# Ordinary products of the identity placed in PE's waits between the stages of a two-block transformer kernel

## The chip, the core and the metric

The kernel runs on one core of a Trainium2 chip. The metric is the device time of one execution in microseconds (us). The program is launched once, with no arithmetic on the host. The engines are called PE (TensorE), ACT (ScalarE), DVE (VectorE), POOL (GpSimd) and SP (SyncE, which issues most transfers).

## What is computed

Two transformer blocks follow one another on a batch of one sequence of 256 tokens with 1,024 channels, all in float32. The reference, cut to its outline:

```python
# first block
mod = silu(c) @ w_ada + b_ada                       # shift, scale and gate rows
h = rms_norm(x, g_pre_mix) * (1 + sc_m) + sh_m
proj = h @ w_in                                      # q, k, v of two kinds of heads, forget gates
mix = concat(fox_attention(...), moba_attention(...))
x = x + gt_m * rms_norm(mix @ w_out, g_post_mix)
h = rms_norm(x, g_pre_ffn) * (1 + sc_f) + sh_f
y = moe_ffn(h, ...)                                  # 32 experts, top 4, a router ahead of them
x = x + gt_f * rms_norm(y, g_post_ffn)
# second block
x = x + 0.5 * swiglu(rms_norm_2(x, ffn1_norm), ...)  # hidden width 2816
x = x + hybrid_mixer(rms_norm_2(x, mix_norm), ...)   # Fourier branch and differential attention
x = x + 0.5 * swiglu(rms_norm_2(x, ffn2_norm), ...)
return rms_norm_2(x, final_norm)
```

## The kernel before, in words

Each engine has one program written out by hand, and the engines meet in semaphores. The activations stay on the chip. The weights are streamed in slabs of 4 MB (`ring`, four slots) and, for the experts, in parts of 2 MB over nine places. A slot or place is filled again when the last product that reads it has been counted, so a transfer's start can hang on PE.

The stages on PE, in order: the rows of the conditioning (`ada_rows`, L1079, 32-row products); `turn_norm(0)` and the projections of the first block (`unit_products`, through the helper `three`, L982 to L984); attention (`scores`, `mix`, `turn_pair`, with more `ada_rows`); the output projection (`tok_rows`); `turn_norm(1)`, the router and the ranks; 32 experts (L1241 to L1326); `norm(2)`, the first feed-forward network (`unit_products` through the helper `pair`, L988 and L990, then `down_products`); `norm(3)`, the second block's projections, the Fourier branch (L1413, L1421), the differential attention (`two_scores`, L1436 and L1439); its output projection; `norm(4)`, the second feed-forward network; and a last norm without PE.

Weights and activations of the large products are split into a high and a low part, each in a form that PE takes in one pass. ACT writes the high part (`weights_high`, L696, a helper through which nearly all of ACT's work runs) and DVE the low part (`weights_low`, L1517). A stage can't start before its normalised activations are there. For that the sum of squares, the root and the scaling run on ACT and DVE for each of two halves of 128 tokens (`XN`, L1570). PE transposes each half in `turn_norm` (L1055, 8 blocks of 128 x 128 each, waiting on `xn`); ACT and DVE then bring the transposed blocks back as high and low parts (`ht_pair`, L696 and L1505, the latter the low part for stages 2 to 4); and the first product of the next unit waits on `ht_low`, block by block (`fresh`). During these steps PE has nothing of its own to do.

The same happens ahead of the first projections (`ht_A`, `ht_D`, then `ht1_low`), ahead of the ranks of the router (`chosen`) and in the differential attention, where `two_scores(2)` waits on `diff_exp`.

Plain float32 products, as opposed to the split ones, appear in the trace as two records each (one product of L1450 is x2 in the rows).

Of the kernel before, what the change touches and what calls it, by code (L numbers as in the profile page):

```python
# [27 lines left out]
P = 128  # L28
# [4 lines left out]
HALF = 512  # L33
# [15 lines left out]
SLOTS = 4  # L49
SLAB = KT * D  # L50
PARTS = 9
PLACES = (0, 1, 2, 4, 5, 6, 7, 3, 8)
DVE_TURN, ACT_TURN = 8, 8
TWO_SIDED = [1, 2, 3, 4, 5, 6, 7, 8, 12, 16, 23, 32, 46, 64, 91]
# [32 lines left out]
def two_blocks(nc, a, const1, const2, out):  # L87
    with ExitStack() as ctx:
# [13 lines left out]
        def sem(name):  # L102
            if name not in sems:
                sems[name] = ctx.enter_context(nc.semaphore(name))
            return sems[name]

        PS = ctx.enter_context(nc.psum_tensor("PS", [P, 8, HALF], F32))
# [34 lines left out]
        ident = K1[:, :]  # L142
# [115 lines left out]
        for g in stream:  # L258
# [7 lines left out]
            if g == FF1:  # L266
                pre_uses = list(uses)
                uses = [n + len([u for u in range(6 * NE) if PLACES[u % PARTS] == 2 * k]) for k, n in enumerate(uses)]
            uses[slot] += 1
# [7 lines left out]
        def part_use(u):  # L277

            place = PLACES[u % PARTS]
            return place, 16 * (u // PARTS + 1 + (pre_uses[place // 2] if place % 2 == 0 and place < 2 * SLOTS else 0))  # L280

        def last_part(place):
            return max(u for u in range(6 * NE) if PLACES[u % PARTS] == place)

        def slab_view(g):
            s = slot_of[g]
            return ring[:, s * SLAB:(s + 1) * SLAB].rearrange("p (k n) -> p k n", k=KT)
# [39 lines left out]
        def piece_views(p):  # L327
            slab, kind, k0, n0 = pieces[p]
            nk, n = (KT, P) if kind == "T" else (2, HALF)
            o = D * (p % 4)  # L330
            high, low = (w[:, o:o + D].rearrange("p (k n) -> p k n", k=nk)
                         for w in ((WHf1, WLf1) if slab < MOE0 else (WHf, WLf)))
            return slab_view(slab)[:, k0:k0 + nk, n0:n0 + n], high, low
# [86 lines left out]
        for p, (slab, *_) in enumerate(pieces):  # L420
            release[slab] = (sem("split_low"), p + 1)
# [4 lines left out]
        slot_full = [sem(f"slot{s}_full") for s in range(SLOTS)]  # L426
        part_full = [slot_full[h // 2] if h % 2 == 0 and h < 2 * SLOTS else sem(f"part{h}_full") for h in range(PARTS)]

# [9 lines left out]
        def spare(e, c):  # L438

            return INL * (NE + 1) + 2 + (NCH - INL) * e + c - INL  # L440
# [10 lines left out]
        def slab_wait(eng, g):  # L451
            eng.wait_ge(slot_full[slot_of[g]], full_count[g])
# [22 lines left out]
        def load_count(eng, e):  # L475

            return eng.value_load(CNT[0:1, bass.ds(e + 1, 1)], min_val=0, max_val=T)
# [40 lines left out]
        def _(sp):  # L518
# [8 lines left out]
            def load_part(u):  # L527
                place = part_use(u)[0]
                if u >= PARTS:
                    v = u - PARTS  # L530
# [446 lines left out]
        def _(pe):  # L977
            mm = nc.tensor.matmul

            def three(out_, lhs, rhs, first, last, **kw):  # L980

                mm(out_, lhs[0], rhs[0], start=first, stop=False, **kw)  # L982
                mm(out_, lhs[0], rhs[1], start=False, stop=False, **kw)  # L983
                return mm(out_, lhs[1], rhs[0], start=False, stop=last, **kw)  # L984

            def pair(bank, high, low, k, first, last):
# [2 lines left out]
                   skip_group_check=True)  # L989
                return mm(PS[:, bank, 0:T], low, HT_PAIR[:, 0, k, :], start=False, stop=last, skip_group_check=True)  # L990

            def tok_rows(p, tt, parts, kt0, bank, first, last):
                _, high, low = piece_views(p)
                t0 = slice(tt * P, (tt + 1) * P)
                for k in range(2):
                    ins = three(PS[:, bank, :], [x[:, kt0 + k, t0] for x in parts], (high[:, k, :], low[:, k, :]),
                                first and k == 0, last and k == 1, skip_group_check=True)
                return ins
# [50 lines left out]
            def turn_norm(k):  # L1049

                for tt in range(TT):
                    pe.wait_ge(sem("xn"), TT * k + tt + 1)
                    for kt in range(KT):
                        o = (kt % 2) * T + tt * P
                        ins = nc.tensor.transpose(PS[:, kt // 2, o:o + P], XN[:, tt, kt * P:(kt + 1) * P], ident)  # L1055
                        if tt == 1 and kt % 2:
                            ins.then_inc(sem("norm_turned"), 1)

            def norm(k):
                turn_norm(k)  # L1060
                if k >= 2:
                    return
                pe.wait_ge(sem("ht_A"), 4 * (k + 1))
                pe.wait_ge(sem("ht_D"), 4 * (k + 1))

            def ada_rows(part):

                slab_wait(pe, ADA[part])
                if part:  # L1070
                    pe.wait_ge(sem("ada_row"), part)
                bank = ADA_BANK[part]
                w = slab_view(ADA[part])
                wide = part in (2, 5)
                mixed = w.rearrange("p k (j t i) -> p k j t i", j=KT, t=QUARTERS)
                for k in range(KT):
                    for t in range(QUARTERS):
                        dst = PS[CH * t:CH * (t + 1), bank, 0:QC]
                        ins = mm(dst if wide else dst.rearrange("p (j i) -> p j i", j=KT), COND[:, k:k + 1].to_broadcast([P, CH]),  # L1079
                                 w[:, k, t * QC:(t + 1) * QC] if wide else mixed[:, k, :, t, :], start=k == 0, stop=k == KT - 1)  # L1080
                ins.then_inc(sem("ada_rows_mm"), 1)
# [5 lines left out]
            mm(PS[0:8, 5, 0:T], RB1, OH, start=True, stop=True).then_inc(sem("opening_mm"), 1)  # L1087
            pe.wait_ge(sem("opening_D"), 3)
            turn_norm(0)
            for part in range(2):  # L1090
                ada_rows(part)
            pe.wait_ge(sem("ht_A"), 4)
            pe.wait_ge(sem("ht_D"), 4)

            def few_columns(bank, w):

                for k in range(KT):
                    t = k % QUARTERS
                    ins = mm(PS[CH * t:CH * (t + 1), bank, 0:T], w[:, k, :], HT[:, k, :], start=k < QUARTERS, stop=k >= QUARTERS)
                return ins  # L1100

            pe.wait_ge(sem("wf_in"), 32)
            few_columns(7, WF).then_inc(sem("f_part_mm"), 1)
            pe.wait_ge(sem("ht1_low"), 2)
            unit_products(m0[0], m0[0] + 4, (HTH1, HTL))
            pe.wait_ge(sem("f_part"), 1)
# [92 lines left out]
            for k in range(KT):  # L1199
                t = k % QUARTERS  # L1200
# [4 lines left out]
            def tokens(tt, h):  # L1205
                for k in range(4):
                    ins = nc.tensor.transpose(PS[:, 2 * tt + h, k * P:(k + 1) * P], HT[:, 4 * h + k, tt * P:(tt + 1) * P], ident)
                ins.then_inc(sem("htok_mm"), 1)
# [6 lines left out]
            tokens(0, 1)  # L1215
            tokens(1, 0)

            pe.wait_ge(sem("chosen"), 1)
            mm(PS[:, 5, 0:NE], TRI[:, 0, 0:P], MK[:, 0, :], start=True, stop=True)
            mm(PS[:, 5, NE:2 * NE], TRI[:, 0, P:T], MK[:, 0, :], start=True, stop=False)  # L1220
# [112 lines left out]
            n = load_count(pe, 0)  # L1333
# [5 lines left out]
            for tt in range(TT):  # L1339
                for h in range(2):  # L1340
                    r = slice(CH * (2 * tt + h), CH * (2 * tt + h + 1))
                    ins = mm(total(tt, h), GTT[r, tt * P:(tt + 1) * P], BDN[r, h * HALF:(h + 1) * HALF],
                             start=True, stop=False, skip_group_check=True)
            ins.then_inc(sem("biased"), 1)
            n_before = n_next = None
            for e in range(NE):
                b = e % 2
                n = load_count(pe, e) if e == 0 else n_next
# [23 lines left out]
            with crowded(pe):  # L1372
                to_spare(pe, ("first_half_mm", "gate_up_mm", "sgt_mm", "expert_down_mm"))
                here = [(lambda m: None, [2 * j, 2 * j + 1]) for j in range(3)]
                with pe.Fori(0, NE) as e:
                    pe.wait_ge(sem("spare_in"), e * 96 + 96)
                    pe.wait_ge(sem("esel"), e + NE + 2)
                    for c in range(INL, NCH):
                        n = spare(e, c)
# [61 lines left out]

            pe.wait_ge(sem("diff_ready"), 1)
            for t in range(8 + 3):
                if t < 8:
                    two_scores(t)
                if t >= 3:
                    s = t - 3
                    pe.wait_ge(sem("diff_turned_sb"), s + 1)
                    for kt in range(2):
                        ins = mm(PS[:, 4 + s % 2, (s // 2) * P:(s // 2 + 1) * P], PT2[:, s % 2, kt * P:(kt + 1) * P],  # L1450
                                 V2[:, kt, (s // 2) * P:(s // 2 + 1) * P], start=kt == 0, stop=kt == 1)
                    ins.then_inc(sem("diff_mixed"), 1)
                if 2 <= t < 10:
                    s = t - 2
                    pe.wait_ge(sem("diff_norm"), s + 1)
                    if s >= 2:
                        pe.wait_ge(sem("diff_turned_sb"), s - 1)
                    for kt in range(2):
                        ins = nc.tensor.transpose(PS[:, 6 + s % 2, kt * P:(kt + 1) * P],
                                                  PD[s % 3][:, 0, kt * P:(kt + 1) * P], ident)  # L1460
                    ins.then_inc(sem("diff_turned"), 1)
# [16 lines left out]
            for j in range(KT):  # L1478
                if j >= 4:
                    pe.wait_ge(sem("merged"), j - 3)  # L1480
                for br, src in enumerate((YT, OT)):
                    w = slab_view(WFA + br)
                    for k in range(4):
                        ins = mm(PS[:, 4 + j % 4, br * T:(br + 1) * T], w[:, k, j * P:(j + 1) * P], src[:, k, :],  # L1484
                                 start=k == 0, stop=k == 3)
# [539 lines left out]
```

## Time and profile before

| what | us |
|---|---|
| three runs, median | 1761.09 |
| three runs, lowest and highest | 1758.66, 1765.42 |
| the profiled execution, its own time | 1758.43 |
| span of the profiled execution, first to last instruction | 1756.3 |
| PE busy | 1477.8 (84%) |
| DVE busy, ACT busy | 737.5, 452.0 |
| mean granted TensorE clock, share of full speed | 0.940 |

The span is cut in the profile in 40 slices of 43.9 us. The granted clock stands in a row of its own (tenths of full speed, 9 being 90% or more), and each stretch asked of the trace gives its mean, where 1.00 is 2.4 GHz and 0.50 is 1.2 GHz. Instructions of PE in one stretch are given as a count, so that the speed of like work at the two levels can be compared.

### The profile page before, as it was taken

To read this page: it belongs to the slowest core of one execution; us is meant where nothing else is said; L and a number is where in the kernel's file an instruction comes from. 1 tells how busy PE (TensorE), PEld (TensorE's weight loads), DVE (VectorE), ACT (ScalarE), POOL (GpSimd) and SP (SyncE) were. 2 spreads that over 40 slices of the span, in tenths; PEclk is the share of its full clock that TensorE was granted. 3 is DMA by queue.
4 is the path that set the end of the run, shared out by engine and by line. 5 is a ranking of instruction groups with operands and counts; after the bars stand their busy time and mean duration, and the time that the engine had idled before them with its cause. 6 is when DMAs were issued, how large, how long until landed. Compare 5 with 4: busy or idle time off the path is not lost. (4 is left out here: it accounts for less than half of the span.)

```text
span 1756.3 us, 26063 instructions
## 1 busy us (share of the span) xinstructions
PE 1477.8 (84%) x10135; PEld 846.5 (48%) x10135; DVE 737.5 (42%) x1408; ACT 452.0 (26%) x860; POOL 24.4 (1%) x48
## 2 busy tenths in 40 slices
PE   3998788887798998679877666659999899989998
PEld 1986523322232332123221111128888768878886
DVE  4645433423242333224231312247774546457764
ACT  2434410000010011000000000035553436255553
POOL 2002000000000000000000000000000000000000
PEclk9999899999899999889998887879999899999999
DMA  9855889999999999999999999943464721144460
GB/s 352 314 207 212 373 354 426 426 425 424 426 425 426 426 414 412 424 426 427 426 425 424 425 426 426 423 195 121 176 231 178 291 97 49 63 189 192 153 255 25
DMA packets 68725, 549.33 MB, mean 313 GB/s; under 512 B 5969, under 2 KB 6746, under 8 KB 43962
## 3 DMA queue, kind: packets, MB, share of 16 engines
q1 hardware_dynamic: 66104, 542.67, 75.0%
q0 software_dynamic: 1744, 3.53, 0.7%
q8 instruction: 137, 2.24, 0.5%
q10 hardware_dynamic: 690, 0.48, 0.1%
q14 instruction: 50, 0.41, 0.1%
HBM read 545.59 MB, written 1.07 MB: 311 GB/s over the span
## 5 line engine op out<-in xcount | busy, mean ns | idle before, releaser
L1259 PE MATMUL PS<-ring,arena 128*32 128x512 f32 x2768 | 347.6, 641 | 91.0 <-DMA ring<-in_w_gate_up 87.1
L988 PE MATMUL PS<-ht_pair,weights_high 128*128 128x512 f32 x832 | 294.7, 399 | 3.2 <-DVE ht_pair L1505 2.8
L1517 DVE TENSOR_TENSOR weights_low<-ring,weights_high 128x1024 fp32r<-128x1024 f32 x204 | 247.5, 1220 | 108.4 <-ACT weights_high L696 108.4
L1863 DVE TENSOR_SCALAR arena<-PS 128x256 f32<-128x256 f32 x47 | 19.9, 423 | 527.3 <-PE PS L1259 527.3
L1259 PEld LDWEIGHTS PS<-ring,arena 128*32 128x32 f32 x2768 | 84.2, 114 | 324.3 <-issue 186.0
L696 ACT ACTIVATE weights_high<-ring 128x1024 fp32r<-128x1024 f32 x204 | 213.7, 1055 | 98.3 <-PE PS L984 94.3
L696 ACT ACTIVATE arena<-PS 128x256 f32<-128x256 f32 (+2 forms) x237 | 100.4, 430 | 523.9 <-PE PS L1316 342.1
L990 PE MATMUL PS<-ht_pair,weights_low 128*128 128x256 f32 x832 | 233.4, 281 | 0.0
L988 PEld LDWEIGHTS PS<-ht_pair,weights_high 128*128 128x128 f32 x832 | 158.3, 190 | 41.5 <-issue 4.3
L696 ACT ACTIVATE arena<-arena 128x256 f32<-128x256 f32 (+2 forms) x113 | 45.7, 405 | 456.1 <-DVE arena L1863 451.2
L990 PEld LDWEIGHTS PS<-ht_pair,weights_low 128*128 128x128 f32 x832 | 158.7, 191 | 0.0
L1316 PE MATMUL PS<-ring,arena 128*32 128x512 f32 x1264 | 145.7, 600 | 12.2 <-PEq L472 11.0
L1326 PE MATMUL PS<-arena 64*128 64x512 f32 x384 | 100.9, 659 | 12.2 <-PEq L472 11.4
L1316 PEld LDWEIGHTS PS<-ring,arena 128*32 128x32 f32 x1264 | 45.2, 110 | 111.6 <-issue 106.8
L1505 DVE SCALAR_TENSOR_TENSOR arena<-arena,vals 128x512 f32<-128x512 f32 x128 | 87.7, 747 | 4.4
L1241 PE MATMUL PS<-XN,arena 128*32 128x256 f32 x768 | 56.0, 427 | 21.7 <-ACTq L472 18.6
L1326 PEld LDWEIGHTS PS<-arena 64*128 64x128 f32 x384 | 40.6, 203 | 60.2 <-issue 58.4
L982 PE MATMUL PS<-weights_high,hidden_high 128*128 128x512 f32 x176 | 68.5, 389 | 0.0
L984 PE MATMUL PS<-weights_high,hidden_low 128*128 128x512 f32 x176 | 68.5, 389 | 0.0
L983 PE MATMUL PS<-weights_low,hidden_high 128*128 128x512 f32 x176 | 68.5, 389 | 0.0
L983 PE MATMUL PS<-ht_pair,weights_high 128*128 128x256 f32 x192 | 55.5, 289 | 0.0
L1540 DVE TENSOR_TENSOR arena<-PS,arena 128x256 f32<-128x256 f32 x60 | 25.4, 423 | 64.6 <-ACT arena L696 64.5
(272 smaller groups left out, 1568.5 us busy)
## 6 DMA issues: line engine op xcount, KB each, us to landing
ring<-in_w_gate_up SPq DMA_DIRECT2D x117, 2048.0 KB, 34.8
ring<-in_w_down SPq DMA_DIRECT2D x54, 2048.0 KB, 35.9
ring<-in_w_ada SPq DMA_DIRECT2D x6, 4096.0 KB, 15.8
ring<-in_w_in SPq DMA_DIRECT2D x6, 4096.0 KB, 13.9
arena<-in_w_gate_up SPq DMA_DIRECT2D x11, 2048.0 KB, 37.6
arena<-in_w_down SPq DMA_DIRECT2D x10, 2048.0 KB, 36.8
ring<-in_ffn_wg SPq DMA_DIRECT2D x4, 4096.0 KB, 13.4
ring<-in_ffn_wu SPq DMA_DIRECT2D x4, 4096.0 KB, 18.8
```

The lines of the kernel that those rows point to most:

```text
L696: return nc.scalar.activation(out_, in_, func, **kw)
L982: mm(out_, lhs[0], rhs[0], start=first, stop=False, **kw)
L983: mm(out_, lhs[0], rhs[1], start=False, stop=False, **kw)
L984: return mm(out_, lhs[1], rhs[0], start=False, stop=last, **kw)
L988: mm(PS[:, bank, :].rearrange("p (a t) -> p a t", a=2), high, HT_PAIR[:, :, k, :], start=first, stop=False, skip_group_check=True)
L990: return mm(PS[:, bank, 0:T], low, HT_PAIR[:, 0, k, :], start=False, stop=last, skip_group_check=True)
L1241: ins = mm(PS[CH * t:CH * (t + 1), ROW_BANK[c % INL], 0:QC], SEL[:, tt, o:o + CH], XN[:, tt, t * QC:(t + 1) * QC], start=tt == 0, stop=tt ...
L1259: ins = mm(PS[CH * t:CH * (t + 1), c % INL, :].rearrange("p (u n) -> p u n", u=2), XTE[b][c % INL][:, KT // 2 * half + k, :], w[:, k % 2, ...
L1316: ins = mm(PS[CH * g:CH * (g + 1), DOWN_BANK[c % INL], :], HID[c % INL][:, k + j, :], w[:, k % 4 + j, h * HALF:(h + 1) * HALF], start=k == ...
L1326: ins = mm(total(tt, h), SGT[b][c % INL][r, tt * P:(tt + 1) * P], YS[c % INL][r, :], start=False, stop=False, skip_group_check=True)
L1505: return v.scalar_tensor_tensor(out=out_, in0=in0, scalar=scalar, in1=in1, op0=op0, op1=op1)
L1517: v.tensor_tensor(low, w, high, ALU.subtract).then_inc(sem("split_low"), 1)
```

## The change

A helper `keep_on(n, bank)` issues n products of the identity matrix by itself, 128 x 128 in plain float32, into the last 128 columns of a bank of PSUM. Nobody reads these results, and they wait for nothing and signal nothing. They are placed on PE ahead of these waits:

- 10 ahead of `ht_A`/`ht_D` and 9 ahead of `ht1_low`, both before the first projections;
- 16 ahead of the second half's `xn` in `turn_norm(1)`;
- 4 ahead of `chosen`;
- 33 and 13 ahead of the two halves' `xn` in `turn_norm(2)`, and 4 after it;
- 10 ahead of the second half's `xn` in `turn_norm(3)` and in `turn_norm(4)`, and 7 and 5 after them;
- 11 at `t == 2` of the differential attention, ahead of the wait on `diff_exp`.

That is 132 products in twelve places. No instruction of another engine changes and no semaphore is added.

```diff
+KEEP_ROWS = {0: (0, 0), 1: (0, 16), 2: (33, 13), 3: (0, 10), 4: (0, 10)}
+KEEP_COLUMNS = {2: 4, 3: 7, 4: 5}
...
+            def keep_on(n, bank):
+
+
+                for _ in range(n):
+                    mm(PS[:, bank, HALF - P:HALF], ident, ident, start=True, stop=True, skip_group_check=True)
+
...
             def turn_norm(k):
 
                 for tt in range(TT):
+                    keep_on(KEEP_ROWS[k][tt], 2)
                     pe.wait_ge(sem("xn"), TT * k + tt + 1)
...
             def norm(k):
                 turn_norm(k)
                 if k >= 2:
+                    keep_on(KEEP_COLUMNS[k], 4)
                     return
...
             for part in range(2):
                 ada_rows(part)
+            keep_on(10, 4)
             pe.wait_ge(sem("ht_A"), 4)
             pe.wait_ge(sem("ht_D"), 4)
...
             few_columns(7, WF).then_inc(sem("f_part_mm"), 1)
+            keep_on(9, 4)
             pe.wait_ge(sem("ht1_low"), 2)
...
             tokens(0, 1)
             tokens(1, 0)
 
+            keep_on(4, 4)
             pe.wait_ge(sem("chosen"), 1)
...
             for t in range(8 + 3):
+                if t == 2:
+                    keep_on(11, 5)
                 if t < 8:
                     two_scores(t)
```

On PE, at the end of the experts and the start of the first feed-forward network, before the change (the names after the arrow are tiles, `waits` names the semaphores):

```order
L1055 MATMUL PS<-ident,XN 128x128 [waits xn]
L1055 MATMUL PS<-ident,XN 128x128 x7
L1055 MATMUL PS<-ident,XN 128x128 [waits xn]
L1055 MATMUL PS<-ident,XN 128x128 x7
L988 MATMUL PS<-ht_pair,weights_high 128x512 [waits ht_low,split_low,unit_A]
```

and in the changed kernel, whose line numbers are larger by 2 to 9 in these rows (L998 is `keep_on`, L1064 the transposes):

```order
L998 MATMUL PS<-ident 128x128 x33
L1064 MATMUL PS<-ident,XN 128x128 [waits xn]
L1064 MATMUL PS<-ident,XN 128x128 x7
L998 MATMUL PS<-ident 128x128 x13
L1064 MATMUL PS<-ident,XN 128x128 [waits xn]
L1064 MATMUL PS<-ident,XN 128x128 x7
L998 MATMUL PS<-ident 128x128 x4
L990 MATMUL PS<-ht_pair,weights_high 128x512 [waits ht_low,split_low,unit_A]
```

Nothing of the old order has moved; three blocks of new products stand ahead of the three waits. On PE ahead of the first projections the changed kernel has:

```order
L1089 MATMUL PS<-ring,cond 32x256 x31
L998 MATMUL PS<-ident 128x128 x10
L1110 MATMUL PS<-arena 32x256 [waits wf_in,ht_D,ht_A]
L1110 MATMUL PS<-arena 32x256 x7
L998 MATMUL PS<-ident 128x128 x9
L984 MATMUL PS<-ht_high_61,weights_high_62 128x256 [waits split_low,ht1_low]
```

Here too the rows without L998 stand as they did, between `ada_rows` and the first unit.

## Rows read from the trace of the kernel before

**Rows 1.** The page, part 2: granted clock and transfers in 40 slices.

```profile
PEclk9999899999899999889998887879999899999999
DMA  9855889999999999999999999943464721144460
```

**Rows 2.** Waits of PE: waiter, releaser, us in total, times, longest.

```profile
PE PS L1259 <- DMA ring<-in_w_gate_up: 87.1, 43, 3.9
PE PS L1055 <- DVE XN L1570: 34.8, 7, 9.9
PE PS L1436 <- ACT arena L696: 3.3, 1, 3.3
PE PS L982 <- DVE weights_low L1517: 3.0, 2, 2.8
PE PS L1099 <- ACT arena L696: 3.0, 1, 3.0
PE PS L1219 <- DVE arena L1806: 1.5, 1, 1.5
```

**Rows 3.** Stretches: length, busy us (instructions) of PE, PEld, DVE, ACT, POOL; PEclk; DMA.

```profile
43.96:49.86 5.90, 5.90 (x28) 5.90 (x28) 3.26 (x3) 1.45 (x4) 0.00 (x0) 0.50 1.03 410
49.86:55.76 5.90, 5.90 (x51) 5.90 (x51) 4.30 (x6) 2.65 (x5) 0.00 (x0) 1.00 1.02 407
204.05:210.20 6.15, 6.15 (x34) 4.44 (x35) 1.96 (x5) 3.60 (x6) 0.00 (x0) 0.50 1.04 445
213.70:220.50 6.80, 5.39 (x52) 2.45 (x51) 2.18 (x10) 0.98 (x2) 0.00 (x0) 0.50 0.99 417
1180.64:1186.50 5.86, 5.86 (x18) 4.99 (x19) 2.20 (x6) 2.86 (x6) 0.00 (x0) 0.50 0.00 0
1375.09:1381.00 5.91, 5.91 (x14) 4.65 (x15) 3.58 (x6) 1.94 (x3) 0.00 (x0) 0.50 1.02 409
1381.00:1387.00 6.00, 6.00 (x27) 4.94 (x27) 2.45 (x2) 2.33 (x3) 0.00 (x0) 1.00 0.17 67
1440.36:1445.90 5.54, 5.54 (x21) 3.91 (x22) 3.26 (x9) 2.26 (x9) 0.00 (x0) 0.50 0.00 0
1445.90:1451.40 5.50, 5.50 (x40) 4.00 (x40) 4.84 (x15) 3.62 (x14) 0.00 (x0) 1.00 0.01 3
1564.76:1568.80 4.04, 4.04 (x13) 3.46 (x14) 2.20 (x6) 2.42 (x4) 0.00 (x0) 0.50 0.00 0
1568.80:1573.00 4.20, 4.20 (x26) 3.67 (x26) 2.83 (x4) 1.87 (x4) 0.00 (x0) 1.00 0.00 0
```

**Rows 4.** Timeline: start, us, what, count [idle before <-releaser], at plain products.

```profile
1447.55 0.61 PE L1450 MATMUL PS<-arena 128*128 128x128 f32 x4
1447.99 0.38 PE L1459 MATMUL PS<-ident,arena 128*128 128x128 f32 x2
```

**Rows 5.** Timeline, around the transposes ahead of the first feed-forward network.

```profile
1171.44 1.97 PE L1055 MATMUL PS<-ident,XN 128*128 128x128 f32 x8 [9.86 <-DVE XN L1570]
1177.49 1.97 PE L1055 MATMUL PS<-ident,XN 128*128 128x128 f32 x8 [4.08 <-DVE XN L1570]
1179.62 3.22 DVE L1505 SCALAR_TENSOR_TENSOR ht_pair<-PS,veccols,ht_pair 128x256 fp32r<-128x256 f32 x8
1180.64 0.77 PE L988 MATMUL PS<-ht_pair,weights_high 128*128 128x512 f32 x1 [1.17 <-DVE ht_pair L1505]
```

**Rows 6.** Timeline, PE, one kind of transpose and of gather at each level.

```profile
198.02 1.09 PE L1055 MATMUL PS<-ident,XN 128*128 128x128 f32 x8 [0.98 <-DVE XN L1570]
204.05 1.97 PE L1055 MATMUL PS<-ident,XN 128*128 128x128 f32 x8 [4.94 <-DVE XN L1570]
216.99 3.64 PE L1241 MATMUL PS<-XN,arena 128*32 128x256 f32 x32 [1.41 <-issue]
```

**Rows 7.** Stretches of 5 us, columns as in rows 3, around the experts' start.

```profile
220.00:225.00 5.00, 4.05 (x34) 1.19 (x30) 1.88 (x6) 0.00 (x0) 0.00 (x0) 0.95 0.39 118
225.00:230.00 5.00, 5.00 (x46) 1.50 (x42) 0.45 (x2) 0.00 (x0) 0.00 (x0) 1.00 0.77 319
```

## Prediction

> **What bounds the kernel now.** I read the profile's slices first. The granted clock is at 9 in most slices, but it dips in those that hold a border between stages, and in the slices from about 260 to 1140 us the transfers stand at 9 [rows 1]. So there are two regimes: the experts are bound by the stream of weights, everything else by PE. The waits of PE say the same: 87.1 us are for the experts' weights, and the other long ones lie at the borders, above all 34.8 us in seven waits on the normalised rows `XN` [rows 2].
>
> The stretches tell what such a border costs beyond the wait itself. After the wait PE works densely, but at a clock of 0.50, which is 1.2 GHz, for another 4 to 6 us, and then it rises to 1.00, 2.4 GHz. Between 43.96 and 49.86 us it issues 28 products, and in the next 5.90 us 51 of the same kind [rows 3]. What PE did before the clock fell was the same each time: it stood still for about 3 us or more. The change gives it something to do there. No new product signals anything, so all gain must come from the clock, and all loss from products that still run when the wait is over.
>
> **What one product costs.** At 2.4 GHz the next instruction starts 0.44 us after a group of four records of the nearest plain product, 128 x 128 in float32 [rows 4]. That is two products, so 0.22 us each; at 1.2 GHz I take twice, 0.44 us, since rows 3 show close to half the rate. The 132 products are then 29 us of PE at full clock. None is on the path if each block ends before its wait does:
> - 10 (2.2 us) in the wait of L1099, 3.0 us; 9 (2.0 us) in the one of L982, 2.8 us [rows 2];
> - 16 (3.5 us) in 4.94 us, the second half's rows in `turn_norm(1)` [rows 6]; 4 (0.9 us) in 1.5 us at `chosen` (L1219) [rows 2];
> - 33 (7.3 us) in 9.86, 13 (2.9 us) in 4.08, and 4 (0.9 us) in the 1.17 us before the first L988 [rows 5], where faster transposes add 0.9 us of room;
> - 11 (2.4 us) in the 3.3 us of L1436 [rows 2];
> - 10 (2.2 us) each in the second half's waits of stages 3 and 4, whose share of the 34.8 us is about 3 us each.
>
> The work that hides them is ACT's and DVE's norm chain, which does not depend on PE. So the terms of cost are nothing. If the clock has fallen in spite of them, the price doubles and most blocks overrun; that is a rival below.
>
> The Trainium skill, "TensorE: Matmul & The Clock Gate", section "Back-to-back issue gap", speaks against the change: a stream of products of 128 columns is spaced at about 81 ns. By that, 33 products would be 2.7 us of a wait of 9.86 us, the clock would fall as before, and the sum would be 1758. The rows on plain float32 products give 0.22 us each and decide it.
>
> **What the clock gives back.** For each border I count the records in the slow stretch and price them at the spacing of like work at full clock [rows 3].
> - First projections: 28 records at 5.90/51 = 0.116 us are 3.24 us instead of 5.90. **2.7 us**. DVE has 3.3 us of work in this stretch, so it keeps up.
> - Router and gather: the second transposes take 1.97 us where the first took 1.09 at full clock [rows 6]. Then 6.15 us with 34 records run at 0.50, and again 6.8 us up to 220.50 [rows 3], among them the gather of 3.64 us [rows 6], which would be near half. The router waits for DVE and ACT between its steps, so I estimate 1.3 us up to `chosen` and 1.9 us behind it, 3.2 us if the clock holds throughout. Four products at `chosen` leave other short waits uncovered, so I take **2.5 us**.
> - First feed-forward: 18 records at 5.80/35 us would save 2.9 us by the rate that holds afterwards; with the 4.20/26 = 0.162 us of the other like stretch it is also 2.9. But the first unit takes its low parts block by block from DVE, 8 in 3.22 us [rows 5], or 0.40 us against 0.33 us for the two records of a block at full clock. DVE's last block at 1182.84 bounds it. **2.8 us**.
> - Second block's projections: 14 records at 6.00/27 = 0.222 us are 3.1 us instead of 5.9. **2.8 us**.
> - Differential attention: 21 records at 5.50/40 = 0.138 us are 2.9 instead of 5.5 us. ACT and DVE are in the loop as well (3.6 and 4.8 us busy in 5.5), so I take **2.2** of the 2.6 us.
> - Second feed-forward: 13 records at 0.162 us are 2.1 instead of 4.0 us. **1.9 us**.
>
> The sum is 14.9 us.
>
> **Does the gain ahead of the experts arrive?** 5.2 us of it lie before a stage that is bound by transfers. It arrives only if the stream starts earlier as well. In the 10 us from 220 us the transfers are busy for 0.39 and 0.77 of the time [rows 7], since the next parts wait for PE's first expert; about 4.2 us stand empty there. PE's lead moves the stream forward by up to that much from the router's part; the first 2.7 us pass whole, since the loads ahead of the experts wait for PE's releases too. So it passes. Behind the experts each border is on PE's own path to the end.
>
> **Against the runs.** The profiled execution took 1758.43 us, so the sum gives 1743.5. It was on the fast side of its runs; from the median of 1761.09 the same sum gives 1746.2. I put the forecast between them, at **1745 us**, 0.9% faster. 0.5% of 1761 is 8.8 us, about what a measurement of this kernel can tell from no change.
>
> **Rivals.**
> 1. *The clock falls at some waits all the same.* The transposes, the products of 32 columns in the router and what is left uncovered (2.6 us ahead of 1171.44, 1 to 1.5 us elsewhere) may be too little work. For it: the clock fell again by 213.70 us after a wait of only 1.5 us [rows 2, 3]. Against it: in most stages the rest is under 1.5 us, and the 13 products after the longest rest would bring the clock back. Half the gain is left: about 1752 us.
> 2. *The stream swallows the first part.* The 5.2 us end as longer waits of L1259, if the early gaps in the transfers close but the experts end when they did. 1745 + 5 = 1750 us. Rows 7 speak against it.
> 4. *Slower: the products run at 1.2 GHz and overrun.* It decides once a block at 0.44 us a product is longer than its wait. At the first feed-forward 33 products from 1161.6 us would take 14.5 us, transposes 2, 13 more 5.7, transposes 2, 4 more 1.8: L988 starts at 1187.6 instead of 1180.64, 7 us late. The pairs of stages 3 and 4 (4.4 against 3 us, then 3.1 and 2.2 more) are late by about 2 us each, the first projections by 2.5, the router by 2, L1436 by 1.5. Together 17 us: about 1776. Against it: each block begins right behind work at full clock, so its first products are at 2.4 GHz, and at 1.2 GHz they are dense work, which is what brought the clock up in each pair of stretches.
>
> **How the numbers follow.** Forecast 0.70; rival 1: 0.12; rival 2: 0.07; rival 3: 0.06; rival 4: 0.05. Inside the forecast the terms could be as high as 16.1 us (3.2 for the router, 2.9 and 2.6 where I took 2.8 and 2.2) and as low as 11. From the profiled execution that is 1742 to 1747, from the median 1745 to 1750; the lowest of the three runs was 2.4 us under their median, so 1740 is the low end. To hold 8 in 10 the range reaches into rivals 1 and 2, to **1740 to 1754**. Under 1752.3, faster by over 0.5%: the forecast, rival 2 and over half of rival 1, 0.85. Within 0.5%: 0.10. Slower: 0.05.
>
> **What would show it.** In the profile of the changed kernel the stretches behind each border should stand at 1.00, with the counts of the fast rows, and the mean clock should rise from 0.940 by some 0.02. The new products should be x66 for the 33, spaced at 0.11 us a record, and end before the transposes, whose own start relative to DVE's `XN` should not move. PE's waits on `XN` should shrink from 34.8 to about 10 us. The experts' first part should be issued 5 us earlier. A step is wrong if a stretch is still at 0.50, if a wait on `XN` vanishes altogether (overrun), or if the wait of L1259 grows by 5 us. The whole is wrong above 1754 us.

## The result and the profile after

The changed kernel takes 1754.70 us, the median of 12 runs (1750.52 to 1760.12), where the kernel before takes 1760.78 on the same chip (12 runs, 1757.68 to 1765.42). The ratio is 0.9965, with a 95% interval of 0.9951 to 0.9979: 6.1 us faster, of 15 to 16 that were forecast. The profiled execution took 1752.92 us (span 1750.7), 5.5 us less than that of before, and its mean clock is 0.956 instead of 0.940.

The page of the changed kernel, part 2, against [rows 1]:

```profile
PEclk9999999999899999899998877889999999999999
DMA  9855899999999999999999999952464721245460
```

The dips in slices 5 and 32 are gone, and one is left in slice 27, behind the experts. Those in slices 11 to 26 lie inside the experts, where PE waits for weights. The stretches that answer to [rows 3], each from the first product of its stage in the new trace (columns as there):

```profile
44.13:50.03 5.90, 5.90 (x49) 5.90 (x50) 4.48 (x4) 2.75 (x5) 0.00 (x0) 1.00 1.02 408
200.91:207.06 6.15, 4.63 (x40) 3.50 (x41) 3.92 (x8) 3.21 (x7) 0.00 (x0) 1.00 1.01 429
211.82:218.62 6.80, 4.42 (x69) 2.67 (x68) 3.39 (x15) 0.98 (x2) 0.00 (x0) 1.00 1.02 439
1181.29:1187.15 5.86, 5.86 (x34) 5.16 (x35) 4.59 (x9) 4.39 (x9) 0.00 (x0) 1.00 0.00 0
1373.89:1379.80 5.91, 5.91 (x26) 4.93 (x27) 4.80 (x7) 2.78 (x4) 0.00 (x0) 1.00 1.03 413
1436.33:1441.87 5.54, 5.50 (x38) 3.97 (x38) 4.95 (x14) 3.59 (x14) 0.00 (x0) 1.00 0.00 0
1558.77:1562.81 4.04, 4.04 (x23) 3.53 (x24) 2.73 (x8) 3.37 (x6) 0.00 (x0) 1.00 0.00 0
```

All seven stand at 1.00 where all stood at 0.50, with 34 records instead of 18, 26 instead of 14, 38 instead of 21, 23 instead of 13. So the products of the identity do hold the clock in these stretches. What remains is where 9 us went. PE's waits in the changed kernel, against [rows 2]:

```profile
PE PS L1272 <- DMA ring<-in_w_gate_up: 85.1, 43, 3.8
PE PS L1064 <- DVE XN L1585: 12.5, 5, 8.4
PE PS L998 <- issue: 6.7, 1, 6.7
PE PS L1449 <- ACT arena L698: 0.9, 1, 0.9
```

The wait on the experts' weights has not grown, so the stream did not swallow the first part. But two of the seven waits on `XN` are gone altogether, and there is a new line: the first of the new products themselves waited 6.7 us, and not for a semaphore. The timeline at the end of the experts, against [rows 5]:

```profile
1157.40 1.99 PE L1339 MATMUL PS<-arena 64*128 64x512 f32 x8 [0.75 <-ACTq L474]
1166.05 9.31 PE L998 MATMUL PS<-ident 128*128 128x128 f32 x66 [6.66 <-issue]
1167.47 0.75 DVE L1585 TENSOR_SCALAR XN<-X,stats 128x1024 f32<-128x1024 f32 x1
...
1173.52 0.75 DVE L1585 TENSOR_SCALAR XN<-X,stats 128x1024 f32<-128x1024 f32 x1
1175.20 1.04 PE L1064 MATMUL PS<-ident,XN 128*128 128x128 f32 x8
1176.07 3.07 PE L998 MATMUL PS<-ident 128*128 128x128 f32 x26
1178.97 1.04 PE L1064 MATMUL PS<-ident,XN 128*128 128x128 f32 x8
...
1181.29 0.47 PE L990 MATMUL PS<-ht_pair,weights_high 128*128 128x512 f32 x1 [0.38 <-DVE ht_pair L1520]
```

`XN` was ready at 1168.22 us (1167.47 + 0.75), 3.17 us earlier than before (1170.64 against 1167.47). So what was gained ahead had come through 32 experts, though not by way of PE, whose last combine (L1326, now L1339, the products that add up the experts' results) stands only 2.20 us earlier (1157.40 against 1159.60). It came with the weights. ACT's next work is the first slab of `in_ffn_wg`, and its part of the norm stands behind that, in the kernel before and then in the changed one:

```profile
1167.89 1.06 ACT L696 ACTIVATE weights_high<-ring 128x1024 fp32r<-128x1024 f32 x1 [3.88 <-DMA ring<-in_ffn_wg]
1168.85 1.04 ACT L696 ACTIVATE XN<-X 128x1024 f32<-128x1024 f32 x1
1170.64 0.75 DVE L1570 TENSOR_SCALAR XN<-X,stats 128x1024 f32<-128x1024 f32 x1
```

```profile
1164.72 1.06 ACT L698 ACTIVATE weights_high<-ring 128x1024 fp32r<-128x1024 f32 x1 [2.91 <-DMA ring<-in_ffn_wg]
1165.69 1.04 ACT L698 ACTIVATE XN<-X 128x1024 f32<-128x1024 f32 x1
```

So `XN` is as early as this transfer lands, 3.17 us earlier. In the changed kernel the transposes then stood behind the 33 products until 1175.20, 7.0 us after their data. The records of PE's instruction sequencer name what kept the 33:

```
kernel    start us   us     what
before    1162.48    6.10   COMPARE_BRANCH
changed   1160.33    5.67   COMPARE_BRANCH
```

This is PE's jump over the code for crowded experts (`with crowded(pe)`), which stands between the last expert and `norm(2)`. In the kernel before it lay inside the wait of 9.86 us, with nothing in the rows of waits to show it. The new products stand behind it. So they begin only when 6.7 of the 8.8 us from the last combine's end (1159.39) to `XN` (1168.22) are over, and by then the clock has fallen: it is at 0.50 from 1162.8 to 1169.6 us. From 1166.05 to 1175.20 are 9.15 us: 3.55 at half rate, and the rest at the 0.223 us a product that the block of 13 shows (26 records between 1176.07 and 1178.97).

Comparing the starts of like instructions in the two traces, as a balance of PE's lead in us (before's start minus the new one):

| up to | lead | of this stage | forecast |
|---|---|---|---|
| first unit of the projections | 2.42 | +2.42 | +2.7 |
| end of attention | -0.46 | -2.88 | 0 |
| product of the biases behind the gather (L1342) | 3.18 | +3.64 | +2.5 |
| weights of the first feed-forward landed | 3.17 | 0.0 | 0 |
| its first unit done | 2.16 | -1.0 | +2.8 |
| first product of the second block | 1.20 | -0.96 | 0 |
| behind it | 4.04 | +2.84 | +2.8 |
| fourth turn of the differential attention | 6.49 | +2.45 | +2.2 |
| first product of the second feed-forward | 5.99 | -0.50 | 0 |
| its first unit done | 7.75 | +1.76 | +1.9 |
| last product | 5.51 | -2.24 | 0 |

Three things are missing: 3.8 us at the first feed-forward, 2.9 us in attention, and some 3.7 us behind the first feed-forward's first unit, most of it in dense work. The router's stretch gave 1.1 us more than its term.

### The profile page after: what moved, and what is told of

It is laid out like the page before. It is cut to its first block and busy times, and to the rows that moved or that the text cites. A ratio compares the mean times of both kernels' runs of the same rounds, so it can differ in the third digit from the quotient of the medians.

```text
span 1750.7 us, 26591 instructions
## 1 busy us (share of the span) xinstructions
PE 1497.0 (86%) x10399; PEld 864.5 (49%) x10399; DVE 738.7 (42%) x1408; ACT 452.1 (26%) x860; POOL 24.7 (1%) x48
## 5 line engine op out<-in xcount | busy, mean ns | idle before, releaser
L1339 PE MATMUL PS<-arena 64*128 64x512 f32 x384 | 103.4, 674 | 9.8 <-PEq L474 8.9
L1339 PEld LDWEIGHTS PS<-arena 64*128 64x128 f32 x384 | 40.9, 206 | 59.0 <-issue 57.4
```

The source lines that it names most:

```text
L1339: ins = mm(total(tt, h), SGT[b][c % INL][r, tt * P:(tt + 1) * P], YS[c % INL][r, :], start=False, stop=False, skip_group_check=True)
```

## Experiments: the jump ahead of the first feed-forward

**e1** takes the 33 products out.

```diff
-KEEP_ROWS = {..., 2: (33, 13), ...}
+KEEP_ROWS = {..., 2: (0, 13), ...}
```

> Edit: the 33 products ahead of the first half's rows of norm 2 are gone, all others stay. Theory 'branch': PE's wait of 9.86 us was in part PE's own jump past the code for crowded experts (the profile shows 6.66 us of 'issue' ahead of the 33), so the 33 could start only 1.8 us before their wait was over and ran 7 us past it. Without them the first L1064 of norm 2 starts right at its XN, L990 starts 0.6 to 0.9 us after DVE's first two low parts, about 4 us earlier against the experts' end than in the changed kernel, and the median falls by 3 to 4 us against it, to 0.993 to 0.995 of the kernel before. Rival 'clock': the 33 are needed to keep the clock; without them the first unit of the feed-forward runs at 0.50 and loses 2.9 us, so the gain is 1 us or none (0.996 to 0.997). Rival 'chance': the shortfall is spread over stages and runs, and this edit moves the median by less than 1 us.

Measured: 1751.23 us, ratio 0.9931 (0.9918 to 0.9944). Leaving out a quarter of the new products gives 3.4 thousandths more, and the intervals do not meet. That is 6.0 us where the table has 3.8, and the intervals allow both. The transposes follow `XN` again. The clock does fall in this wait, but the 13 products behind it bring it back before the first product of the unit.

**e2** keeps the 33, but ahead of the jump.

```diff
             chunks(pe, n_before, NE, combine(1), [sem("combined")])
+            keep_on(33, 2)
             with crowded(pe):
```

> Edit: the same 33 products stand ahead of the test for crowded experts and its jump instead of behind it. Theory 'branch': PE's queue holds them while its sequencer fetches the code behind the jump, so they run from the end of the last combine for 7.3 us (some of them at 1.2 GHz if the clock is low there), end about when the rows come, and L990 is not late; clock 1.00 in the first unit; median 0.992 to 0.995 of before, no worse than without the 33. If instead the sequencer takes the jump only once all 33 have run, the 6 us come after them: transposes start 13 us after the last combine, 3 us late, and the median is as the changed kernel's (0.9965). Rival 'clock' (33 is too many because they run at 1.2 GHz, the jump has no part in it): the products take 14 us from the combine and the stage is as late as in the changed kernel.

Measured: 1749.20 us, ratio 0.9934 (0.9920 to 0.9948). The timeline of e2 at this place:

```profile
1158.97 1.99 PE L1339 MATMUL PS<-arena 64*128 64x512 f32 x8 [0.76 <-ACTq L474]
1161.12 7.61 PE L998 MATMUL PS<-ident 128*128 128x128 f32 x66 [0.16 <-PEq L474]
...
1169.97 0.75 DVE L1586 TENSOR_SCALAR XN<-X,stats 128x1024 f32<-128x1024 f32 x1
1170.95 1.22 PE L1064 MATMUL PS<-ident,XN 128*128 128x128 f32 x8 [2.23 <-DVE XN L1586]
```

The same 66 records start 0.16 us after the last combine instead of 6.66, take 7.61 us instead of 9.31, and end ahead of `XN`. The jump now runs beside their tail (3.68 us from 1167.21) and costs 0.2 us. So the jump is the cause of this loss, and the place of the products the remedy. Holding the clock through this wait is worth no more than leaving the 33 out: 0.9934 and 0.9931 can't be told apart.

**e3** has the products of the first feed-forward network alone (33, 13 and 4).

> Edit: of the change only norm 2's products stay (33, 13, 4). Theory 'branch': this part alone loses about 1 us (3.8 us late, 2.8 us given back by the clock): ratio 1.000 to 1.001. The prediction's step (2.8 us gained, nothing lost) would give 0.9984. Rival 'chance': as the step.

Measured: 1763.51 us, ratio 1.0009 (0.9998 to 1.0021). Its trace has the 7.03 us on `issue` again, and its lead over that of before goes from -3.50 at the last combine to -4.4 behind the first unit, -0.9, close to the changed kernel's -1.0. The part that was to bring 2.8 us brings nothing.

## Experiments: the other parts by themselves

**e4** has only the 10 and 9 ahead of the first projections.

> Edit: of the change only the 10 and 9 products ahead of the first projections stay. In the profile of the changed kernel the lead of 2.4 us that they bring was lost again in attention, where DVE's L1763 took 2.77 us beside POOL's copy and the clock fell twice. Theory 'given back in attention': the lead is 2.4 us at the start of attention and under 1 us at its end, ratio 0.9995 to 1.0005. Prediction's step: the lead reaches the end, 2.4 to 2.7 us, ratio 0.9985. Rival 'chance': the lead at the end of attention lies anywhere between -1 and 3 us by where the clock falls, and the median is in between, 0.999.

Measured: 1758.83 us, ratio 0.9989 (0.9979 to 0.9998), 1.9 us. The first unit starts 3.17 us before that of the kernel before, 0.5 more than the term; 1.52 of it are left at attention's end. The lead lies between those of the theory and of the prediction's step, and the time is what the rival 'chance' named, though its interval holds all three.

**e5** has only the products of norms 3 and 4 and those of the differential attention.

```diff
-KEEP_ROWS = {0: (0, 0), 1: (0, 16), 2: (33, 13), 3: (0, 10), 4: (0, 10)}
-KEEP_COLUMNS = {2: 4, 3: 7, 4: 5}
+KEEP_ROWS = {0: (0, 0), 1: (0, 0), 2: (0, 0), 3: (0, 10), 4: (0, 10)}
+KEEP_COLUMNS = {2: 0, 3: 7, 4: 5}
```

> Only the products of norms 3 and 4 and those ahead of the third pair of scores are left; none stands in front of attention, the router or the jump over the code of the crowded experts. By the changed kernel's trace these three places gave 2.8, 2.3 and 1.8 us. Theory 'the terms were right where PE's own jump is not behind the products': 6.9 us faster than the kernel before, a ratio of 0.996, no loss at norm 2 (its first products of the second block as early as before), clock 1.00 at the three borders. Rival 'gains behind are lost again by the chip's choice of a slower beat of the products': 4 to 5 us, 0.997 to 0.998, with the records of the second half of the gated FFN at 10.6 us per 60 rather than 10.4. If they come to under 3 us, the three terms were read too high.

Measured: 1756.82 us, ratio 0.9978 (0.9968 to 0.9989), 3.9 us. In its trace the three borders give 2.80, 2.45 and 1.86 us, all within 0.3 us of their terms. But the ratio of 0.996 was not reached: between the second and the third it lost 4.8 us. Two of the reasons stand in the timeline of e5:

```profile
1504.39 2.75 PE L1496 MATMUL PS<-arena,ring 128*128 128x256 f32 x8 [2.42 <-issue]
...
1536.09 0.77 PE L984 MATMUL PS<-weights_high,merged_parts 128*128 128x512 f32 x1 [2.15 <-DVE merged_parts L1993]
```

At both places the clock was at 0.50 for the next 3.4 us (1505.4 to 1508.8, 1536.2 to 1539.6). The wait of 2.15 us on `merged_parts` is in the trace of before too (ahead of 1535.45), and there the clock stayed up. The rival in the expectation (a slower beat) named about the right time, but not this cause: the second feed-forward of e5 keeps before's beat.

**e6** has only the 16 of norm 1 and the 4 ahead of the ranks.

> Only the 16 products of norm 1 and the 4 ahead of the ranks are left, so attention is as before. Theory 'the lead in front of the gather passes whole through the stretch where the experts wait for their weights': the router's stretch gives 2.5 (the prediction's term) to 3.6 us (the changed kernel's trace), the sort of the weights starts that much earlier, and the last combine ends that much earlier, ratio 0.998 to 0.9985. Rival 'the stretch in front of the experts' weights swallows it': under 0.5 us at the last combine, 0.9995 to 1.000.

Measured: 1761.42 us, ratio 1.0000 (0.9990 to 1.0010). The router's stretch gave 1.8 us in its trace, short of the 2.5 to 3.6 expected. The clock then fell from 216.0 to 226.2 us, and between the biases and the last combine 1.8 us were lost again. The rival holds in time: for this part alone no gain can be measured. That it passes whole, as the changed kernel's trace shows, is not the rule.

The four parts come to +0.9, -1.1, -2.2 and 0.0 thousandths, -2.4 together, against -3.5 (-4.9 to -2.1) for the whole. Within their intervals they add up.

## Experiments: attention and the first expert

**e7** is e2, and POOL's copy, with the memset behind it, waits for DVE.

```diff
             pool.wait_ge(sem("att_mm"), NHEAD // 2)
+            pool.wait_ge(sem("att_norm"), NHEAD // 2 - 1)
```

> e2 (the 33 moved ahead of the branch) and, beside it, POOL's copy of the biases waits until DVE has done all but the last of attention's divisions, so it no longer runs beside DVE's division of the head-pair before the last. Theory 'POOL's copy beside it stretches DVE's division': the four operations take 1.0 to 1.4 us in place of 2.8 to 3.0, and attention ends up to 1.6 us earlier against e2: ratio 0.992 to 0.9935. Rival 'the division was long for the clock or for chance': it stays at 2.8 us or so wherever POOL's copy stands, and the ratio is e2's 0.9934 or above it.

Attention of the changed kernel, and then of e7:

```profile
162.88 0.97 POOL L666 COPY arena<-arena 128x512 f32<-128x512 f32 x1 [25.98 <-PE PS L1156]
163.50 2.77 DVE L1763 TENSOR_SCALAR arena<-arena,stats 128x128 f32<-128x128 f32 x4
164.00 1.86 POOL L668 MEMSET arena<- 128x2048 f32 x1 [0.15 <-POOL arena L666]
166.32 1.54 PE L1178 MATMUL PS<-ident,arena 128*128 128x128 f32 x6 [2.71 <-DVE arena L1763]
```

```profile
162.97 1.01 DVE L1765 TENSOR_SCALAR arena<-arena,stats 128x128 f32<-128x128 f32 x4
164.11 1.29 PE L1179 MATMUL PS<-ident,arena 128*128 128x128 f32 x6
164.12 0.61 POOL L667 COPY arena<-arena 128x512 f32<-128x512 f32 x1 [26.70 <-issue]
```

In the changed kernel PE released POOL's copy 3.5 us earlier than before, ahead of DVE's division instead of 0.46 us into it. The four operations took 2.77 us (1.36 before, 1.01 elsewhere), and PE stood 2.71 us. The four records apart show that it is less the copy than the memset behind it (128 x 2048) that costs: three of them take 0.27 to 0.43 us, and the third goes from 164.04 to 166.01, 0.15 us past the memset's end (165.86). In e7 the four take 1.01 us, and 2.47 us of lead are left at attention's end, where e2 has -1.29. Not all of these 3.8 us are the division: the clock was at 0.50 for 13.7 us in e2's attention (158.0 to 171.7) and for 6.8 in e7's. In time it does not show: 1749.85 us, ratio 0.9937 (0.9924 to 0.9950), the same as e2.

**e8** is e2 with 6 and 11 more products ahead of two of attention's turns, where PE waited 1.82 and 2.96 us in the kernel before.

```diff
+                if p in (4, 6):
+                    keep_on(11 if p == 6 else 6, 7)
                 if p >= 1:
                     turn_pair(p - 1)
```

> e2 and, beside it, 6 and 11 more products of the identity ahead of two of attention's turns, where PE waited 1.82 and 2.96 us in the kernel before. Theory 'attention lost the lead of the first projections because the clock fell in these two waits': no fall of the clock between 155 and 175 us, 2 to 3 us of lead kept at attention's end where e2 has lost 4.3 of 3.05, ratio 0.991 to 0.992. Rival 'the lead goes into DVE's long division beside POOL': the clock holds but the lead at attention's end is still under 0, ratio as e2's 0.9934.

Measured: 1746.31 us, ratio 0.9916 (0.9901 to 0.9930), as expected. The clock does not fall in attention, and 3.34 us of lead stand at its end. With PE faster, POOL is through most of its work before the division, which takes 1.01 us. The ratio is not apart from e2's, as their intervals overlap. Of 5.08 us at the biases, though, 0.04 are left at the last combine: the clock was at 0.50 from 211.0 to 221.2 and from 238.3 to 245.1, while the first expert's products were to free the places of the stream.

**e9** adds to e8 products in two more waits, **e10** is e9 with e7's wait of POOL, and **e11** is the changed kernel with that wait alone.

```diff
+            keep_on(8, 4)
             pe.wait_ge(sem("pool_kept"), 3)
...
+            keep_on(9, 2)
             pe.wait_ge(sem("merged_low"), KT)
```

> e8 and, beside it, 8 products of the identity ahead of the first expert's gather (where PE waits 1.8 to 2.0 us behind its own jump, and the clock then fell for the first expert's products) and 9 ahead of the products of the merged columns (a wait of 2.15 us, behind which the clock fell for 3.4 us in three of the traces and stayed up in the others). Theory 'the lead is lost in the first expert because its products run at 1.2 GHz and free the weight ring later': no low clock between 205 and 245 us, at least 4 of some 5 us of lead at the gather are still there at the last combine (e8 kept 0.0 to 0.7), ratio 0.988 to 0.990. Rival 'what the first expert gets is swallowed by the queue of weights anyway': the clock holds and the lead at the last combine is under 2 us, ratio as e8's 0.9916.

> e9 and e7's wait of POOL in one. e8's trace had no meeting of POOL and DVE any more, since POOL's copy and memset were over before the division began. Theory 'with attention's clock held, POOL's wait adds nothing': the division at 1.01 us as in e8, ratio equal to e9's within 0.001. Rival 'POOL's later copy delays what follows the copy of the biases': slower than e9 by 1 to 2 us.

> The changed kernel with e7's wait of POOL alone, so that POOL's copy does not run beside DVE's seventh division. Theory 'the meeting of POOL and DVE cost the changed kernel its lead in attention': the four operations take 1.01 us, not 2.77, the lead at attention's end is 1.5 us or more (changed kernel: -0.46), and the ratio comes down from 0.9965 by up to 0.001. Rival 'the clock took it': the division is 1.01 us and the lead at attention's end stays under 0.5 us.

e9: 1746.12 us, ratio 0.9912 (0.9897 to 0.9928). Two stretches of e9 around the first expert (columns as in [rows 3]):

```profile
205.00:225.00 20.00, 17.16 (x168) 9.56 (x166) 7.88 (x33) 4.22 (x11) 0.00 (x0) 1.00 0.96 396
225.00:245.00 20.00, 16.66 (x152) 5.51 (x148) 9.26 (x21) 3.03 (x6) 0.00 (x0) 1.00 0.95 391
```

The clock holds at 1.00, and of 4.44 us at the biases 3.42 are left at the last combine, short of the 4 expected; at `XN` of norm 2, which follows the weights, the lead is 4.76 us, where e8 has 0.60. All the traces divide in this way. Five have a low clock somewhere between 223 and 250 us (e1, e3, e6, e8, e11), and these lose 1.5 to 4.5 us against before's trace between the biases and that `XN`; the other seven stay within 0.4 us. In time e9 is not to be told from e8, so what this is worth there is not shown. Its median is the lowest of all, 15 us (0.9%) faster than the kernel before and clearly faster than the changed one.

e10: 1748.22 us, ratio 0.9923 (0.9907 to 0.9939). The division takes 1.01 us in both, and the ratio is 0.0011 above e9's with intervals that overlap: neither expectation is excluded. e11: 1754.14 us, ratio 0.9956 (0.9941 to 0.9970). Here too the division takes 1.01 us; but the clock fell at 143.1 and at 160.2 us, and the lead at attention's end is 0.94 us, between what the two theories said. It is better than the changed kernel's -0.46, but in time (0.9956 against 0.9965) not resolved.

## Why the prediction missed

**What held.** The clock holds at the borders (rival 3 is out), and the prices of the borders were right wherever the products could run in the wait: 2.42 for 2.7, 2.84 for 2.8, 2.45 for 2.2, 1.76 for 1.9. A product costs 0.223 us, as rows 4 gave. The Trainium skill, "TensorE: Matmul & The Clock Gate", section "Back-to-back issue gap", has 81 ns for products of 128 columns; the trace does not agree for plain float32, and at these borders the clock did not fall as the prediction's sum by that figure would have it.

At the router the 3.64 us for a term of 2.5 were luck. Eight other traces have the same products there, and in those with no more ahead of the gather the clock fell all the same, between 211.0 and 216.0 us (e1, e2, e6, e7, e8, e11); they gained 1.7 to 2.5 us. PE waits 1.8 to 2.0 us ahead of the gather on `issue` in them, and no product of the change covers that.

Rival 2 is in part true. The gain ahead of the experts was still whole at `XN` in the changed kernel's trace, 3.17 of 3.18 us, but e1 has the same code up to there and lost 4.5 us on the way, with the clock at 0.50 from 215.5 to 225.7 and from 242.8 to 249.6 us. "So it passes" holds for traces in which the first expert runs at full clock.

**The step that failed** is "The work that hides them is ACT's and DVE's norm chain, which does not depend on PE. So the terms of cost are nothing", for the 33 of 9.86 us. I read that idle time as free for PE from 1161.6 on, because the rows put it down to DVE's `XN`, which did come last. But 6.1 us of it were PE's own jump, which any instruction placed behind it has to sit out. The room for the 33 was 1168.2 - 1166.05 = 2.2 us, about 10 products at full clock. They made the first product of the unit 3.8 us late (1181.29, against 1180.64 - 3.17), so the term of 2.8 us came out at -1.0. e1 and e2 show it from two sides, e3 by itself. The other half of the sentence had a gap as well: the norm chain does not depend on PE, but here it stood behind the landing of `in_ffn_wg`, so the wait had three causes, of which the rows name the last. Rival 4 had the form of this loss, an overrun that makes `XN`'s wait vanish, and its half rate did hold for the first 3.55 us. But it did not have the jump, and it charged the overrun to all places; it came at one.

**What attention took.** It shows as 2.9 us in the table: the clock fell in it in either kernel, and POOL's memset held up DVE's division. I had written that "the first 2.7 us pass whole" without looking at what an earlier PE releases there. But little of the 2.9 us needs the change. e3, e5 and e6 run before's code up to this point, and they too lose 2.9 to 3.2 us in attention against before's trace and stand 3.5, 1.8 and 2.4 us behind it at the end; e5 has the long division as well (2.76 us). So that trace was a lucky one there, and a lead against it is understated by some 2 to 3 us. That attention can be made faster is what e8 suggests (3.34 us of lead at its end, 0.9916 against e2's 0.9934, with intervals that overlap).

**What is open, and may be chance.** The balance loses 0.96 and 2.24 us in the two feed-forward networks, where both kernels run the same instructions at a clock of 1.00. The trace of before, then of the changed kernel, in the second:

```profile
1600.00:1640.00 40.00, 40.00 (x233) 35.01 (x232) 27.09 (x43) 23.92 (x45) 0.00 (x0) 1.00 0.48 185
```

```profile
1600.00:1640.00 40.00, 40.00 (x228) 34.64 (x228) 26.82 (x41) 23.18 (x43) 0.00 (x0) 1.00 0.47 182
```

That is 233 records against 228 in 40 us. The slower beat of the second network is also in e3, e6 and e9, the faster one in the other eight experiments, with products in front of it or without, so the new products do not set it. Whether it goes by the execution or by something in each kernel is not shown, as each has one trace. Together with the clock falls that come in one trace and not in the next, this is why a single pair of traces can't price parts of 2 us. The medians of the parts alone are uncertain by some 2 us as well.

What stays open: why the jump takes 6 us, what sets the beat, and why the clock falls at one wait of 2 us and not at the next.

## What to carry to other kernels

An idle time that ends with a semaphore isn't all free: before you put work into it, look in the sequencer's records for a branch or other work of the engine's own inside it, and put filler ahead of that, not behind. Filler in a wait is worth what follows at the lower clock, and it is cheap to give it too little: e1 without its largest block was as fast as e2 with it. When an engine is made faster, list what it releases on the idle engines; here POOL's copy and memset stood beside a division on DVE that PE waits for, though a trace of the old code has that meeting too. And hold a loss against a second trace of the old code before you explain it.

## What the runs showed of the hardware

- Plain products of the identity, read by nobody, kept the granted clock at 1.00 at six borders where it had been 0.50 for 4.0 to 6.8 us behind the wait. At five of them it held in every trace that had the products; at the gather, behind a wait of 1.8 us that no product covers, it held in the changed kernel's trace and fell in six others.
- The jump of PE over the code of the crowded experts took 5.67 to 6.10 us in eight traces, and 3.34 to 3.81 us in the five where it ran beside products.
- One of DVE's operations of 128 x 128 (`TENSOR_SCALAR`, L1763, otherwise 0.28 to 0.35 us) took 1.97 us when it began 0.04 to 0.11 us after POOL's memset of 128 x 2048, and ended 0.15 us behind it, in five traces. A `TENSOR_TENSOR` of 128 x 1024 that began 0.11 us after the memset took its usual 1.23 us (e8, e9). Where only POOL's copy of 128 x 512 stood beside the four operations they took 1.36 to 1.38 us instead of 1.01 (three traces).
- The same dense products at a clock of 1.00 have two beats, 233 and 228 records in 40 us.
- A wait of 2.15 us left the clock up in the trace of before and was followed by 3.4 us at 0.50 in that of e5.
